# Feed-forward weights in pairs of slots, with rows of 16 KB

## The edit

Slots 78 to 185 (the 25th feed-forward slot to the last) are stored as 54 pairs. A pair is one transfer of 2 MB with one row of 16 KB in each partition, and rows stand in memory without a gap. It goes into two neighbouring homes; nine such pairs of homes are used, 18 homes, and homes 3, 8 and 13 are no longer used from there on. A load waits until both homes are free, and TensorE waits for the pair before it uses the first of its slots. The last pair is loaded as one slot and two halves. Slots 0 to 77 are loaded as before.

```diff
+FIRST_PAIR = STREAM.index(("ffn", 24))
+PAIRS_OF_SLOTS = (SLOTS - FIRST_PAIR) // 2
+PAIR_HOMES = [(4, 5), (6, 7), (14, 15), (16, 17), (18, 9), (11, 10), (12, 0), (1, 2), (21, 22)]
+
 TAKES = [(b, None) for b in [*range(8), 21, 22]]
-for _i in range(SLOTS):
+for _i in range(FIRST_PAIR):
...
+def last_single(b):
+
+    return max(i for i in range(FIRST_PAIR) if TAKES[i][0] == b)
+
+
+PAIR_HOMES.sort(key=lambda homes: max(last_single(b) for b in homes))
...
+        doubled = [at(RING_AT[b], f"pair{b}", [P, 2, SLOT]) for b, _ in PAIR_HOMES]
...
+        def pair_of(i):
+
+            return divmod(i - FIRST_PAIR, 2)
+
+        def pair_sem(k):
+
+            return slot_in[PAIR_HOMES[k % len(PAIR_HOMES)][0]]
+
         def slot(i):
-            return ring[TAKES[i][0]]
+            if i < FIRST_PAIR:
+                return ring[TAKES[i][0]][:]
+            k, odd = pair_of(i)
+            return doubled[k % len(PAIR_HOMES)][:, odd]
 
         def arrived(engine, i):
-            before = len([m for m in range(i) if TAKES[m][0] == TAKES[i][0]])
-            engine.wait_ge(slot_in[TAKES[i][0]], 16 * (before + 1))
+            if i < FIRST_PAIR:
+                b = TAKES[i][0]
+                engine.wait_ge(slot_in[b], 16 * (len([m for m in range(i) if TAKES[m][0] == b]) + 1))
+            else:
+                k, _ = pair_of(i)
+                b = PAIR_HOMES[k % len(PAIR_HOMES)][0]
+                before = len([m for m in range(FIRST_PAIR) if TAKES[m][0] == b]) + k // len(PAIR_HOMES)
+                engine.wait_ge(pair_sem(k), 16 * (before + 1))
...
-            for i in range(2, SLOTS - 1):
+            for i in range(2, FIRST_PAIR):
...
-            last_b, (_, before) = TAKES[SLOTS - 1]
-            slot_used(sp, before)
-            for n in range(2):
-                sp.dma_start(ring[last_b][:, half_slot * n:half_slot * (n + 1)], ends[4 + n]
-                             ).then_inc(slot_in[last_b] if n else last_half_in, 16)
+            for k in range(PAIRS_OF_SLOTS):
+                h = k % len(PAIR_HOMES)
+                if k < len(PAIR_HOMES):
+                    for b in PAIR_HOMES[h]:
+                        slot_used(sp, last_single(b))
+                else:
+                    slot_used(sp, FIRST_PAIR + 2 * (k - len(PAIR_HOMES)) + 1)
+                if k < PAIRS_OF_SLOTS - 1:
+                    sp.dma_start(doubled[h][:], doubles[k]).then_inc(pair_sem(k), 16)
+                else:
+
+                    sp.dma_start(doubled[h][:, 0], doubles[k, :, 0]).then_inc(pair_sem(k), 16)
+                    for n in range(2):
+                        sp.dma_start(doubled[h][:, 1, half_slot * n:half_slot * (n + 1)], ends[4 + n]
+                                     ).then_inc(last_half_in[n], 16)
...
-                if n == 0:
-                    pe.wait_ge(last_half_in, 16)
-                else:
-                    arrived(pe, SLOTS - 1)
+                pe.wait_ge(last_half_in[n], 16)
...
-    rows = np.zeros((SLOTS - 3, P, PITCH), np.float32)
-    rows[:, :, 0:SLOT] = slots[2:-1]
-    return rows, np.concatenate([first, last])
+    rows = np.zeros((FIRST_PAIR - 2, P, PITCH), np.float32)
+    rows[:, :, 0:SLOT] = slots[2:FIRST_PAIR]
+    doubles = slots[FIRST_PAIR:].reshape(PAIRS_OF_SLOTS, 2, P, SLOT).transpose(0, 2, 1, 3)
+    return rows, doubles, np.concatenate([first, last])
```

More of the change, by code:

```diff
@@ L137, in then, with build @@
         self.wait()
-def build(nc, stream, ends, xt_in, x_own, vecs, consts, picks, onehot, table, lam_in, dt_in, b_in, c_in, bglu_in, gatew_in, w2_in,
+def build(nc, stream, doubles, ends, xt_in, x_own, vecs, consts, picks, onehot, table, lam_in, dt_in, b_in, c_in, bglu_in, gatew_in, w2_in,
           ffn_gain, fin_gain, out):
@@ L283, in build @@
         first_half_in = [sem(f"first_half{n}_in") for n in range(2)]
-        last_half_in = sem("last_half_in")
+        last_half_in = [sem(f"last_half{n}_in") for n in range(2)]
         b_sem = [sem(f"b{n}_in") for n in range(4)]
@@ L1861 @@
     gw = gw.transpose(1, 0, 3, 2, 4).reshape(P, KT, JT, 12)
-    rows, ends = weight_stream(a)
-    shared = dict(stream=rows, ends=ends, vecs=vecs, picks=group_picks(), onehot=bucket_rows(), table=a["rpb_table"], lam=lam,
+    rows, doubles, ends = weight_stream(a)
+    shared = dict(stream=rows, doubles=doubles, ends=ends, vecs=vecs, picks=group_picks(), onehot=bucket_rows(), table=a["rpb_table"], lam=lam,
                   dt=a["ssm_log_dt"][0].reshape(GROUPS, 1), b=b, c=c, bglu=bglu, gatew=gw,
@@ L1876 @@
     nc = _bacc.Bacc("TRN2", target_bir_lowering=False, num_devices=CORES, dynamic_dma_scratch_size=256)
-    order = ["stream", "ends", "xt", "x_own", "vecs", "consts", "picks", "onehot", "table", "lam", "dt", "b", "c", "bglu", "gatew", "w2",
+    order = ["stream", "doubles", "ends", "xt", "x_own", "vecs", "consts", "picks", "onehot", "table", "lam", "dt", "b", "c", "bglu", "gatew", "w2",
              "ffn_gain", "fin_gain"]
```

## What the kernel has to compute

```python
D_MODEL = 2048; SEQ = 256; D_FF = 5632        # float32
for l in range(DEPTH):                        # DEPTH = 1
    h = rms_norm(x, attn_norm[l])
    proj = h @ w_in[l]
    ...                                       # s5_glu and nsa_mixer
    x = x + jnp.concatenate([y_ssm, y_nsa], axis=-1) @ w_out[l]
    h = rms_norm(x, ffn_norm[l])
    x = x + (jax.nn.silu(h @ w_ffn_gate[l]) * (h @ w_ffn_up[l])) @ w_ffn_down[l]
return rms_norm(x, final_norm)
```

## The kernel as it stood

| | before |
|---|---|
| time, median of 3 runs | 634.1 us |
| the profiled execution: its time, its span on the slowest core | 628.46 us, 626.7 us |
| spans of the 8 cores | 622.1 to 626.7 us |
| bytes read from HBM by that core | 201.61 MB |
| mean rate over the span | 324 GB/s |
| TensorE busy | 447.6 us (71%) |
| VectorE, ScalarE, GpSimd busy | 164.7, 116.8, 109.4 us |
| chain that ended last | DMA 64%, TensorE 12%, VectorE 10% |
| of it ring<-stream | 59% |

### One profiled run, no edit

The page is one execution under the profiler, slowest core; times in us unless marked ns, Lnnn a source line. Parts: engine busy times, 40 slices in busy tenths (PEclk is TensorE's granted clock), DMA queues, the critical chain, the costliest instruction groups (busy, mean ns, idle before and its releaser), DMA issues.

```text
span 626.7 us, 8769 instructions; the slowest of 8 cores (622.1 to 626.7 us)
## 1 busy us (share of the span) xinstructions
PE 447.6 (71%) x3824; PEld 228.9 (37%) x3824; DVE 164.7 (26%) x275; ACT 116.8 (19%) x206; POOL 109.4 (17%) x167
## 2 busy tenths in 40 slices
PE   3999989998796498766566666666656566566564
PEld 3899978797474253322121111221212100000000
DVE  4877769899760421000000000000000000000000
ACT  5836663343213332000000000000000100000000
POOL 4789988730000100000000000000000000000000
PEclk9999999799999598755555555555555855555557
DMA  8999999989799999999999999999999999999993
GB/s 226 337 328 317 329 317 315 339 272 316 234 320 332 342 340 340 329 345 340 337 343 341 339 331 343 340 345 341 336 334 344 339 341 343 323 343 339 346 343 151
DMA packets 31019, 203.04 MB, mean 324 GB/s; under 512 B 3671, under 2 KB 5176, under 8 KB 7556
## 3 DMA queue, kind: packets, MB, share of 16 engines
q1 hardware_dynamic: 29624, 201.29, 95.3%
q10 hardware_dynamic: 1356, 1.19, 0.6%
HBM read 201.61 MB, written 0.85 MB: 323 GB/s over the span
## 4 chain that ended last, share of the span: by engine, by line
DMA 64%; PE 12%; DVE 10%; POOL 7%; issue 3%; ACT 2%; SPq 1%; POOLq 0%; ACTq 0%; DVEq 0%
DMA ring<-stream 59%; PE ps L1320 11%; DMA bt<-bias_copies 3%; DVE low L967 2%; DVE part L967 2%; POOL tmp L474 2%; DMA ring<-ends 2%; POOL ang L474 2%; DVE up L1208 2%; DVE bu L967 1%; POOL pow_in L474 1%; DVE agg L1093 1%; DVE bu L1252 1%; POOL rows_f L474 1%; PE ps L1323 1%
## 5 line engine op out<-in xcount | busy, mean ns | idle before, releaser
L1320 PE MATMUL ps<-ring,h_t 128*32 128x256 f32 x1408 | 156.0, 595 | 85.3 <-DMA ring<-stream 84.6
L1320 PEld LDWEIGHTS ps<-ring,h_t 128*32 128x32 f32 x1408 | 52.1, 152 | 182.9 <-DMA ring<-stream 120.9
L1320 PE MATMUL ps<-ring,ff_t 128*32 128x512 f32 (+1 forms) x360 | 80.3, 987 | 52.4 <-DMA ring<-stream 52.4
L1320 PE MATMUL ps<-h_parts,w_hi 128*128 128x256 f32 x512 | 71.6, 291 | 10.7 <-ACT w_hi L673 10.7
L1320 PEld LDWEIGHTS ps<-h_parts,w_hi 128*128 128x128 f32 x512 | 66.3, 195 | 14.9 <-ACT w_hi L673 11.4
L967 DVE TENSOR_TENSOR ff<-ps,sg 128x128 f32<-128x128 f32 x11 | 3.2, 292 | 242.8 <-ACT sg L955 242.8
L967 DVE TENSOR_TENSOR low<-ring,w_hi 128x1024 fp32r<-128x1024 f32 x39 | 52.3, 1345 | 15.1 <-ACT w_hi L673 14.4
L1320 PEld LDWEIGHTS ps<-ring,ff_t 128*32 128x32 f32 x360 | 9.4, 137 | 122.9 <-DMA ring<-stream 90.5
L673 ACT ACTIVATE w_hi<-ring 128x1024 fp32r<-128x1024 f32 x40 | 41.4, 1052 | 35.2 <-PE ps L1320 32.1
L955 ACT ACTIVATE sg<-ps 128x128 f32<-128x128 f32 x11 | 3.1, 278 | 239.0 <-PE ps L1320 239.0
L1320 PE MATMUL ps<-h_parts,low 128*128 128x256 f32 x256 | 37.0, 288 | 3.1 <-DVE low L967 3.0
(11 more groups left out here) (217 smaller groups left out, 381.9 us busy)
## 6 DMA issues: line engine op xcount, KB each, us to landing
ring<-stream SPq DMA_DIRECT2D x183, 1024.0 KB, 32.8
ring<-ends SPq DMA_DIRECT2D x6, 512.0 KB, 12.1
xt<-xt SPq DMA_DIRECT2D x4, 512.0 KB, 9.0
b_sb<-b SPq DMA_DIRECT2D x4, 512.0 KB, 10.4
bias_copies<-bias_sb ACTq DMA_DIRECT2D x1, 576.0 KB, 17.9
c_sb<-c SPq DMA_DIRECT2D x1, 512.0 KB, 7.5
bt<-bias_copies ACTq DMA_DIRECT2D x4, 128.0 KB, 14.5
gate_w<-gatew SPq DMA_DIRECT2D x1, 384.0 KB, 10.9
```

The costliest lines, as they stand in the source:

```text
L1320: return nc.tensor.matmul(o, a, b, start=start, stop=stop)
```

## Forecast, written ahead of the run

The prediction took the kernel to be bound by its weight transfers where the change acts. Fewer small packets (3 us) and longer rows (1 us) gave 630 us, between 620 and 640.

## Measured

Run time stayed within half a per cent, down by 0.34%.

The kernel after takes 632.17 us (median of 20 runs), the kernel before 633.9 us (20 runs beside them): ratio 0.9966, 95% interval 0.9951 to 0.998. That is 2.2 us less, with an interval of 1.3 to 3.1 us; the medians of all runs lie only 1.7 us apart, because two of the 20 runs of after (639.65 and 640.08 us) had one die slower at a lower clock, and the ratio leaves them out.

The account below looks back on a forecast made before the run.

Parts of the forecast that it names:

- What bounds the stretch: From 260.9 us TensorE waits for weight transfers; the 108 paired slots, about 333 us, set the end, and no byte is removed.
- The price of a packet: On the main queue, an extra packet costs at most 54 ns, from comparing the early and steady stretches.
- the small packets: Each transfer has 16.4 packets under 512 B; halving them saves 28 ns a slot, 3 us in all.
- the rows: Halving the row packets of the paired slots was put at 1 us, though the packet price would give over 20 us.
- The likeliest outcome named: Whole kernel faster by over 0.5%, chance 0.48; within 0.5% had 0.28 and slower 0.24.
- The reservation about memory: If memory rather than the engines sets the 340 GB/s, a larger packet just takes twice as long; over 20 us not believed.
- The missing gap: Paired rows at multiples of 16 KB collide in memory: rate drops 1.5%, kernel takes 639 us; slower had chance 0.24.
- Homes and the transition: With 18 homes for 21, pairs lead TensorE by only 12 slots, 37 us, against 33.8 us to landing; queue not dry.
- The tail: After the last slot, still loaded in halves behind a single one, the tail of 3.5 us stays within 0.5 us.

## Looking back

### Why the prediction was right in its direction and range, and wrong in its sum

**What bounds the stretch: right.** The forecast was that the loads of the weights set the end and that no byte is saved. TensorE waits for the slots or pairs from about 260 us to the last ones, and over 300 to 600 us the 16 engines are over 99% occupied at 338 to 343 GB/s in all kernels that read from HBM. The main cause of the small result is that this rate is set by the read from memory: with half the packets it stayed the same to within a per cent (338 GB/s for 340 in the profiled executions), each packet simply taking twice as long (688 ns for 341), while with the source of these weights moved into SBUF the same engines moved 421 GB/s in 8 KB packets and the kernel took 563.5 us.

**The price of a packet: wrong, and this is the step of the sum that failed.** The prediction took at most 54 ns of an engine for a packet, from the difference between the first 60 us and the steady stretch. From that it got 3 us for halving the small packets (under 512 B, 16 with each transfer), and it put the rows at 1 us by judgement. Measured: with pairs of 2 MB but rows of 8 KB, 1.1 MB apart, small packets halved, the ratio was 1.0014 (0.9998 to 1.0029); with the two rows of 8 KB next to each other it was 0.9986 (0.997 to 1.0001). A gain of 3 us would be 0.9952, which neither interval holds. So the 3 us do not exist. The rows, put at 1 us, are the larger term: one packet of 16 KB for two of 8 KB from the same place moved the ratio from 0.9986 to 0.9951 on one chip, 2.2 us (1.8 us by the medians). That is 53 pairs x 128 packets = 6,784 fewer, 424 on each engine, or 4 to 5 ns for a packet. At 54 ns the row packets would have given 23 us.

The trace of the kernel before shows in part why the price was so high. Packets, MB and share of the 16 engines of its main queue from 10 to 60 us, and from 60 to 100 us:

```profile
q1 hardware_dynamic: 3005, 15.68, 96.2%
q1 hardware_dynamic: 1886, 12.56, 96.6%
```

These are 49.1 engine-us per MB at 192 packets per MB, and 49.2 at 150, against 46.9 at 137 in the steady stretch. Leaving out the start from idle queues brings the price down from 54 to 41 ns only. But the stretch from 60 to 100 us pays as much for a MB with far fewer packets, so the number of packets alone does not make the early stretches dearer; what does stays open.

**What was luck.** Two errors of opposite sign met: small packets that were worth nothing that shows stood in the sum at 3 us, and longer rows that were worth about 2 us stood at 1. The forecast was 4 us less; the measurement is 2.2 us less beside its own runs of before (ratio 0.9966, 0.9951 to 0.998) and 3.1 us less on another chip. The range of 620 to 640 us also holds no change at all. The likeliest outcome named, faster by over 0.5% (0.48), did not come: 0.34%, and 0.49% on the other chip, lie in the class given 0.28.

**The reservation about memory: right.** The prediction refused the 20 us that its own price gave for the rows, because a larger packet would just take twice as long if memory set the rate. It did, to within a per cent.

**The missing gap: not what was feared.** The way to the slower side was that rows without the gap of 512 bytes collide in memory, 1.5% of rate. With single slots and rows of 8 KB, taking the gap away did cost, but 0.28% of the time (1.0011 to 1.0045), 1.8 us. With rows of 16 KB the kernel without the gap gave 0.9951 and 0.9966 on two chips, and with it 0.9948: no loss that can be told from the difference between chips, and none of 1.5%. "DMA: Bandwidth & Descriptors" of the Trainium skill, section "Latency and other measured facts", tells of copies between HBM tensors that ran at 207 GB/s with a row pitch of 512 KiB, 164 at 2 MiB and 103 at 4 MiB, and at 214 with 4 KiB of padding on the last. No run here had such a pitch; with rows of 8 KB the effect was 0.28% of the time.

**Homes and the transition: right.** The queue did not run dry with 18 homes for 21 and a lead of 12 slots. The engines stayed full through the transition. The windows of after on its slowest core, 262 to 350 us (busy us of TensorE, its weight loads, VectorE, ScalarE, GpSimd; then granted clock, DMA share, GB/s):

```profile
262.00:300.00 38.00, 22.80 (x246) 9.19 (x242) 0.58 (x2) 0.89 (x4) 0.00 (x0) 0.63 1.00 326
300.00:350.00 50.00, 28.76 (x263) 11.12 (x267) 0.58 (x2) 0.89 (x4) 0.00 (x0) 0.57 1.00 341
```

The 326 GB/s of the first window need not be the transition's. From 260 to 300 us cores 0 and 1 ran at 329 and 328 GB/s in this execution and the other six at 336 to 342, with the same program; on the other chip the same kernel gave 338 to 346 GB/s there on all eight. That two neighbouring cores slowed together would fit a memory that they share; no run here tests that.

**The tail: the group missed, the end as forecast.** TensorE's last group of matmuls, 3.5 us before, was to change by 0.5 us at most. It grew to 6.1 us on the slowest core, because the last whole pair is used in it, and TensorE does not wait once it has begun. The time from the last landed weights to the end of the span hardly moved: 6.5 us for 6.3 on the slowest core, and 5.8 to 6.5 us on all cores of both.

What stays open: whether memory bounds the read by its bandwidth or by the time that a read takes, why longer packets save 0.35% of the time all the same, and whether reading neighbouring rows one after the other gives a part of its own.

### What to carry to other kernels

When DMA is at 99% of 16 engines, that does not say that the engines are the limit. Divide busy time by packets before and after a change of size, or feed the same transfers from SBUF once: here 421 GB/s against 339 showed that the engines had a quarter to spare and that the read from HBM was the limit. Don't take the price of a packet from two stretches that differ in more than their packets: here it came out at 54 ns, and one experiment that changed the packets alone, from 8 to 16 KB, gave 4 to 5 ns on each engine.

### What the runs showed of the hardware that was not expected

The granted clock of TensorE in the feed-forward stage was higher after the change, though its work stayed the same. With single slots it worked 1.9 us and waited 1.2 us, and the clock stood at 0.50, its lower level of 1.2 GHz, in most windows. Windows of before, then of after, with the columns as above:

```profile
350.00:400.00 50.00, 30.59 (x258) 9.91 (x258) 0.58 (x2) 0.89 (x4) 0.00 (x0) 0.52 1.00 341
400.00:450.00 50.00, 32.01 (x262) 10.04 (x258) 0.58 (x2) 0.89 (x4) 0.00 (x0) 0.50 0.99 341
```

```profile
350.00:400.00 50.00, 26.13 (x262) 10.66 (x258) 0.58 (x2) 0.89 (x4) 0.00 (x0) 0.67 1.00 338
400.00:450.00 50.00, 29.17 (x270) 11.72 (x274) 0.58 (x2) 0.89 (x4) 0.00 (x0) 0.63 1.00 339
```

With pairs it worked 3.4 us and waited 2.8 us at a time, and the clock was 0.67 and 0.63 in the same windows, a mix of its levels of 1.2 and 2.4 GHz. It was higher than with single slots in all kernels with pairs from HBM (mean over the span 0.73 to 0.79 in the profiled executions) and not in the one with single slots and no gap (0.69 to 0.71). It brings no time here, as TensorE waits for data in either case.

Loads also stood in the queue for longer the fewer packets they had: the median from issue to landing was 33.8 us for single slots, 41 us for pairs in 8 KB packets, 52 us for pairs in 16 KB packets. At 339 GB/s that is 11.5, 13.9 and 17.6 MB in flight, worked out from these medians. Only the last comes near what its homes hold (18 slots, 18.9 MB); single slots had 21 homes, 22.0 MB. What kept the others below it stays open.
